# Attention scores of two units in one TensorE operation, in four PSUM banks; transposes share one bank, dense products have two

## The chip, the cores and the metric

The kernel runs on 8 cores of one Trainium2 chip. Each core computes half of one of the four sequences (2048 tokens). The metric is the device time in microseconds of the slowest core, from one execution; the table below has the median of three. The instruction names are those of the profile: PE is TensorE, PEld its weight load, DVE VectorE, ACT ScalarE, POOL GpSimd, SP SyncE.

## The reference, cut to what matters

One decoder layer with two branches:

```
h   = x @ W_in + b_in                  # -> q | k | v | z | gate_a | gate_g
y_a = sliding_window_attention(q, k, v, sinks) @ W_branch_attn
y_g = spatial_gating(gelu(z)) @ W_branch_gmlp
mix = sigmoid(gate_a) * y_a + sigmoid(gate_g) * y_g
x   = LayerNorm(alpha * x + mix @ W_out)
x   = LayerNorm(alpha * x + relu(x @ W_up)^2 @ W_down)
```

The attention has 16 query heads and 4 key/value heads of 64 elements, blocks of 128 queries and a window of 128 keys. Each query sees keys of its own block and the one before, under a mask. The softmax has one extra term per head (the sink):

```
scores = einsum('bnqhgd,bnshd->bnhgqs', qb, k_band) * scale
m = max(max(scores), sink);  p = exp(scores - m)
denom = sum(p) + exp(sink - m)
out = einsum('bnhgqs,bnshd->bnqhgd', p / denom, v_band)
```

## The kernel before, in words

**Groups and stages.** A core works through its 2048 tokens in two groups of 1024 (`group(g, ...)`, NB = 8 blocks). A group runs the gating branch, the key/value projection, the attention stage, the output projection, and the MLP. In the trace the attention stages lie at about 105 to 217 us and 603 to 714 us.

**Order.** Operations are recorded with `P.op(engine, function, reads, writes)` in program order; buffers carry the dependencies, and the eight PSUM banks are eight such buffers (`B_ps[0..7]`): whoever writes a bank waits for the readers of what was in it. `schedule` (line 95) then orders each engine's list before anything runs. It is a greedy list scheduler. It looks at the next few recorded operations of every engine (16 on PE, 12 on DVE, 8 on ACT, 6 on POOL) and takes the one that can start first, with 0.06 us added for each place it would jump. The durations it counts with are written by hand (`.cost`). On the chip each engine then runs its list in this order, and waits where a dependency isn't met.

**The attention stage.** There are 32 units per group, `(th, hk, b)`: a half of the group, a key/value head, a block of 128 queries. A unit passes through six functions, one step of the loop apart:

- S, `att_S(t)` (line 948): four matmuls with 64 rows each (two row halves of the array, `p_`, times two query halves, `sub`) into banks 0 and 1. Then on DVE two operations that add the mask and take the row maximum (line 969), and a small one for the negative maximum; on ACT two exponentials. For the last of four units POOL forms the sink terms (line 985).
- T, `att_T` (line 990): six transposes of the probabilities into bank 2 or 3 in turn, then a copy to SBUF by DVE or ACT (`either`).
- V, `att_V` (line 1009): eight matmuls with the values into bank 4.
- C, `att_C` (line 1026): on DVE the denominator, its reciprocal, and the product into `ablk`, from bank 4.
- A, `att_A` (line 1039): after each fourth unit eight transposes of `ablk` into bank 2 or 3 (the same turn as T), then a copy into `attnT`.

Between them stand the dense units D: eight matmuls of 128x512 (`mm8`, line 457) into the next bank of the list `[5, 6, 7]`, then an evacuation by ACT (the tanh of a gate), DVE (a branch product) or either (a query projection). There are 8 query, 32 gMLP and 16 attention-gate units in the list. The loop has 37 steps, and `per = len(dense + gas[:6]) / NT` hands out 46 of the units over them, 1.24 per step:

```python
att_C(t - 4)
att_S(t)
...                      # first half of this step's dense units
att_T(t - 2)
att_A(t - 5)
...                      # second half of them
att_V(t - 3)
```

After the loop the rest of the dense units follows with all eight banks. `load_ln(0)` loads the LayerNorm rows over `ablk` and the masks when the last A has read them.

**Weights** come through a ring of six slots of 1 MB: POOL issues the next load when a slot has been released.

Of the kernel before, what the change touches and what calls it, by code (L numbers as in the profile page):

```python
# [9 lines left out]
ALU = mybir.AluOpType  # L10
# [7 lines left out]
NB = 8  # L18
# [224 lines left out]
def build_program():  # L243
# [24 lines left out]
    with contextlib.ExitStack() as st:  # L268
# [3 lines left out]
        P = Prog(nc)  # L272
# [18 lines left out]
        masks = lnf[:, 1024:1792].rearrange("p (a n) -> p a n", a=2)  # L291
# [17 lines left out]
        bes = sb("bes", [128, 3, 32])  # L309
# [44 lines left out]
        def rot(name, n):  # L354
            v = cyc.get(name, 0)
            cyc[name] = (v + 1) % n
            return v
# [3 lines left out]
        def set_banks(banks):  # L361
            pool["banks"] = banks
            pool["i"] = 0
# [27 lines left out]
        def timed(o, cost, table=None):  # L391
            o.cost = cost
            o.table = table
            return o
# [19 lines left out]
        def tt(out, in0, in1, op, R, W, eng="dve"):  # L414
            return timed(P.op(eng, lambda e: e.tensor_tensor(out=out, in0=in0, in1=in1, op=op), reads=R, writes=W), dve_cost(out))  # L415
# [248 lines left out]
        def group(g, prev, bzv_buf):  # L664
# [274 lines left out]
                dense.append([q_] if i < 7 else [q_, rel((g, "q", 0)), rel((g, "q", 1))])  # L939
                dense.append(gbs.pop(0))  # L940
            dense += gbs
            set_banks([5, 6, 7])

            units = [(th, hk, b) for th in range(2) for hk in range(4) for b in range(4)]
            NU = len(units)
# [2 lines left out]
            def att_S(t):  # L948
                th, hk, bb = units[t]
                blk = th * 4 + bb  # L950

                def f(e):
                    r = None
                    for sub in range(2):
                        for p_ in range(2):
                            base = p_ * 64
                            r = e.matmul(ps[:, p_, sub * 192:(sub + 1) * 192],  # L957
                                         lhsT=qT[base:base + 64, th, hk, 2 * bb + sub].rearrange("p c q -> p (c q)"),
                                         rhs=kdT[base:base + 64, hk, blk * 128 + sub * 64:blk * 128 + sub * 64 + 192], start=True, stop=True)
                    return r  # L960
                P.op("pe", f, reads=[B_q[2 * hk][th], B_q[2 * hk + 1][th]] + B_kd[hk], writes=[B_ps[0], B_ps[1]]).cost = 0.37
                ms, bms = h2(2 * rot("ms", 2))
                mi = 1 if (g == 0 and blk == 0) else 0
                ai = (t // 4) % 3
                mx = amx[:, ai, :]
                mk = masks[:, mi, :].rearrange("p (s n) -> p s n", s=2)
                mv = ms.rearrange("p (s r) -> p s r", s=2)[:, :, 0:384].rearrange("p s (a n) -> p s a n", a=2)
                for sub in range(2):
                    o = P.op("dve", (lambda sub: lambda e: e.tensor_tensor_reduce(  # L969
                        out=mv[:, sub], in0=ps[:, 0:2, sub * 192:(sub + 1) * 192], in1=mk[:, sub].unsqueeze(1).broadcast_to([128, 2, 192]),  # L970
                        scale=1.0, scalar=-3.0e38, op0=ALU.add, op1=ALU.max, accum_out=mx[:, 2 * bb + sub:2 * bb + sub + 1]))(sub),
                        reads=[B_ps[0], B_ps[1], C["masks"]], writes=[bms[sub], B_mx[ai][bb][sub]])
                    o.cost = 0.5
                stt(mx[:, 8 + 2 * bb:10 + 2 * bb], mx[:, 2 * bb:2 * bb + 2], -0.125, negsk4[:, hk:hk + 1].broadcast_to([128, 2]), ALU.mult, ALU.min,
                    B_mx[ai][bb] + [C["sinks"]], [B_nm[ai][bb]])
                pt, bslot = h1(4 + rot("P", 3))
                bpt = parts(2, bslot)
                p16 = pt.bitcast(BF16)[:, 0:768].rearrange("p (a n) -> p a n", a=2)
                for sub in range(2):
                    act(p16[:, :, sub * 192:(sub + 1) * 192], mv[:, sub], AF.Exp, [bms[sub], B_nm[ai][bb]], [bpt[sub]],  # L980
                        bias=mx[:, 8 + 2 * bb + sub:9 + 2 * bb + sub], scale=0.125).cost = 0.52
                cx[t].update(p16=p16, bpt=bpt + bslot)
                if bb == 3:
                    bt = bes[:, ai, :]
                    P.op("pool", lambda e: e.tensor_tensor(
                        out=bt[:, 0:16].rearrange("p (b j) -> p b j", b=8), in0=negsink[:, hk * 2:hk * 2 + 2].unsqueeze(1).broadcast_to([128, 8, 2]),
                        in1=mx[:, 8:16].unsqueeze(2).broadcast_to([128, 8, 2]), op=ALU.subtract), reads=B_nm[ai] + [C["sinks"]], writes=[B_bes[ai]])
                    act(bt[:, 16:32], bt[:, 0:16], AF.Exp, [B_bes[ai]], [B_bes[ai]], scale=-1.0)

            def att_T(t):  # L990
                c = cx[t]
                b = 2 + rot("ptb", 2)
                PTp = ps[:, b, :].bitcast(BF16)

                def f(e):
                    r = None
                    for p_ in range(2):
                        for i in range(3):
                            r = e.transpose(out=PTp[:, (p_ * 3 + i) * 128:(p_ * 3 + i + 1) * 128], in_=c["p16"][:, p_, i * 128:(i + 1) * 128],  # L999
                                            identity=identb[:])  # L1000
                    return r
                timed(P.op("pe", f, reads=c["bpt"] + [C["ident"]], writes=[B_ps[b]]), 0.34)
                pts, bpts = h1(7 + rot("PT", 2))
                pv = pts.bitcast(BF16)[:, 0:768]
                c["pts"] = pv.rearrange("p (a i q) -> p a i q", a=2, i=3)
                c["bpts"] = bpts
                either(pv, PTp[:, 0:768], [B_ps[b]], bpts)

            def att_V(t):
                th, hk, bb = units[t]  # L1010
                blk = th * 4 + bb
                c = cx[t]
                Ov = ps[:, 4, 0:512].rearrange("p (j w) -> p j w", w=128)

                def f(e):
                    r = None
                    for sub in range(2):
                        for p_ in range(2):
                            out = Ov[:, 2 * sub + p_, 0:65]
                            e.matmul(out, lhsT=c["pts"][:, p_, 2 * sub, :], rhs=Vaug[:, blk + sub, hk, 0:65], start=True, stop=False)  # L1020
                            r = e.matmul(out, lhsT=c["pts"][:, p_, 1, :], rhs=(Vhi if sub else Vlo)[:, blk, hk, 0:65], start=False, stop=True)  # L1021
                    return r
                timed(P.op("pe", f, reads=c["bpts"] + [B_V[blk], B_V[blk + 1], B_V[NB + 1], B_vl[blk], B_vh[blk]], writes=[B_ps[4]]), 0.25)
                c["Ov"] = Ov

            def att_C(t):
                th, hk, bb = units[t]
                c = cx[t]
                ai = (t // 4) % 3
                di = t % 2  # L1030
                d = den[:, di, :]
                Ov = c["Ov"]
                tt(d[:, 0:4], Ov[:, :, 64:65].rearrange("p j o -> p (j o)"), bes[:, ai, 16 + bb * 4:20 + bb * 4], ALU.add, [B_ps[4], B_bes[ai]], [B_den[di]])
                P.op("dve", lambda e: e.reciprocal(out=d[:, 4:8], in_=d[:, 0:4]), reads=[B_den[di]], writes=[B_den[di]]).cost = 0.1
                bi = (t // 4) % 2
                tt(ablk[:, bi, bb, :].rearrange("p (j d) -> p j d", j=4), Ov[:, :, 0:64], d[:, 4:8].unsqueeze(2).broadcast_to([128, 4, 64]), ALU.mult,
                   [B_ps[4], B_den[di]], [B_ablk[bi]])

            def att_A(t):
                th, hk, bb = units[t]  # L1040
                if bb != 3:
                    return
                bi = (t // 4) % 2
                b = 2 + rot("ptb", 2)
                AT = ps[:, b, :].bitcast(BF16)

                def f(e):
                    r = None
                    for b4 in range(4):
                        for sub in range(2):  # L1050
                            r = e.transpose(out=AT[:, (2 * b4 + sub) * 128:(2 * b4 + sub + 1) * 128], in_=ablk[:, bi, b4, sub * 128:(sub + 1) * 128],  # L1051
                                            identity=identb[:])
                    return r
                timed(P.op("pe", f, reads=[B_ablk[bi], C["ident"]], writes=[B_ps[b]]), 0.45)
                either(attnT[:, th, 2 * hk:2 * hk + 2, :].rearrange("p c (s q) -> p s c q", s=8), AT.rearrange("p (s c q) -> p s c q", s=8, c=2),
                       [B_ps[b]], [B_at[th]])
# [372 lines left out]
```

How the kernel before makes its waits and increments, by code:

```python
            def run(eng_name, eng, tail=()):  # L199
                known = {}
                for o in prog.ops[eng_name]:
                    need = {}
                    for d in o.deps:
                        k = id(d.ev_sem)
                        if k not in need or need[k][1] < d.ev_val:
                            need[k] = (d.ev_sem, d.ev_val)
                    for k, (s, v) in need.items():
                        if known.get(k, 0) >= v:
                            continue
                        eng.wait_ge(s, v)
                        known[k] = v
                    r = o.fn(eng)
                    if o.dma:
                        rs = r if isinstance(r, (list, tuple)) else [r]
                        assert len(rs) == o.ndma
                        for ins in rs:
                            ins.then_inc(o.ev_sem, 16)
                    elif o.signal:
                        r.then_inc(o.ev_sem, 1)
                for o in tail:
                    eng.wait_ge(o.ev_sem, o.ev_val)
```

## Time and profile before

| | us |
|---|---|
| median of 3 runs | 1023.45 (1023.17 to 1023.72) |
| the profiled execution | 1023.09 |
| its span on the slowest core (core 3), first to last instruction | 1021.6 |
| spans of the eight cores | 1020.1 to 1021.6 |
| PE busy on core 3 | 1008.6 |
| DVE busy | 586.6 |
| ACT busy | 344.3 |
| POOL busy | 101.9 |

Busy time is the time in which at least one instruction of the engine was running. Matmuls overlap in the pipeline, so a busy PE is one that always has a matmul under way. The duration of a matmul in a row is from its start to the modelled end of its results; what it costs the stream is the distance to the next start, or its piece in the chain of work that ended last.

### The profile page before, as it was taken

The numbers are of one execution on the slowest core, as the hardware profiler recorded it, in microseconds if no ns is written. First come the engines' busy times: TensorE is split into PE (matmuls) and PEld (weight loads), VectorE is DVE, ScalarE is ACT, GpSimd is POOL, SyncE is SP. The second block draws the span as 40 slices with busy tenths as digits, with TensorE's granted clock in tenths as the row PEclk, the third lists the DMA queues.
The fourth block names the chain that finished last, engine by engine and source line by source line (L and its number), as shares of the span: only waits on it lengthen the run. The fifth ranks groups of instructions, "written<-read, shape, count | busy, mean of one in ns | idle before, by whom it ended". The sixth has DMA issues, their size and how long they took to land.

```text
span 1021.6 us, 17073 instructions; the slowest of 8 cores (1020.1 to 1021.6 us)
## 1 busy us (share of the span) xinstructions
PE 1008.6 (99%) x5918; PEld 495.3 (48%) x5918; DVE 586.6 (57%) x1255; ACT 344.3 (34%) x539; POOL 101.9 (10%) x160
## 2 busy tenths in 40 slices
PE   8999999999999999999999999999999999999996
PEld 3456555554444444444444645555444444444443
DVE  3866788846785312344576738886496842134354
ACT  0356554531324200331124655444132430023221
POOL 4210000000110000001123000000010100010013
PEclk9999999999999999999999999999999999999999
DMA  9996143253687902953198322543266564087022
GB/s 158 190 174 114 32 76 62 43 145 74 132 145 150 156 5 41 164 84 84 82 172 148 66 42 43 88 69 72 85 144 125 84 126 80 1 125 123 1 83 83
DMA packets 20630, 98.85 MB, mean 97 GB/s; under 512 B 2369, under 2 KB 3265, under 8 KB 12098
## 3 DMA queue, kind: packets, MB, share of 16 engines
q0 software_dynamic: 13200, 73.14, 43.8%
q1 hardware_dynamic: 7346, 24.61, 7.0%
q8 instruction: 49, 0.80, 0.3%
q14 instruction: 35, 0.29, 0.1%
HBM read 162.50 MB, written 8.39 MB: 167 GB/s over the span
## 4 chain that ended last, share of the span: by engine, by line
PE 95%; DMA 3%; POOL 1%; DVE 0%; issue 0%; DVEq 0%; POOLq 0%
PE ps L457 64%; PE ps L1228 21%; DMA ring<-wst 3%; PE ps L999 2%; PE ps L957 2%; PE ps L857 1%; PE ps L1020 1%; PE ps L1021 1%; PE ps L1145 1%; PE ps L1051 1%; PE ps L785 1%; PE ps L1241 1%; POOL xT_s L549 0%; POOL ring L549 0%; DVE scr L418 0%
## 5 line engine op out<-in xcount | busy, mean ns | idle before, releaser
L457 PE MATMUL ps<-reg,ring 128*128 128x512 bf16 x1536 | 344.9, 379 | 0.0
L457 PE MATMUL ps<-xT_s,ring 128*128 128x512 bf16 x1104 | 251.2, 377 | 0.4 <-DMA ring<-wst 0.4
L457 PEld LDWEIGHTS ps<-reg,ring 128*128 128x128 bf16 x1536 | 147.4, 98 | 175.7 <-issue 4.4
L1228 PE MATMUL ps<-ring,reg 128*128 128x512 bf16 x992 | 214.8, 379 | 0.0
L429 ACT ACTIVATE scr<-ps 128x512 f32<-128x512 f32 x128 | 76.5, 598 | 259.2 <-PE ps L457 254.7
L457 PEld LDWEIGHTS ps<-xT_s,ring 128*128 128x128 bf16 x1104 | 102.6, 98 | 116.8 <-issue 6.3
L1228 PEld LDWEIGHTS ps<-ring,reg 128*128 128x128 bf16 x992 | 97.1, 98 | 117.0
L418 DVE SCALAR_TENSOR_TENSOR reg<-ps,scr 128x512 bf16<-128x512 f32 x128 | 88.5, 691 | 111.2 <-ACT scr L429 111.0
L429 ACT ACTIVATE scr<-scr,amx 128x384 bf16<-128x384 f32 x128 | 71.6, 609 | 64.3 <-DVE amx L418 56.2
L969 DVE CUSTOM_DVE_ANT_1 scr<-ps,lnbuf 128x384 f32<-128x384 f32 x128 | 69.3, 546 | 29.6 <-PE ps L957 29.0
L485 POOL DMA_DIRECT2D ring<-wst x62 | 34.6, 562 | 424.7 <-PE ps L457 169.6
L418 DVE SCALAR_TENSOR_TENSOR reg<-reg,ps 128x1024 f32<-128x1024 f32 x16 | 19.5, 1222 | 90.5 <-PE ps L1228 90.5
L429 ACT ACTIVATE scr<-ps,hgate 128x512 f32<-128x512 f32 x64 | 43.7, 683 | 77.0 <-PE ps L457 75.9
L418 DVE SCALAR_TENSOR_TENSOR scr<-scr,lst,lnbuf 128x1024 f32<-128x1024 f32 (+1 forms) x47 | 57.8, 1234 | 7.1 <-POOL lst L1296 6.6
L457 PE MATMUL ps<-ring,reg 128*128 128x512 bf16 x256 | 57.9, 379 | 0.0
L652 POOL TENSOR_TENSOR lst<-lst,mhalf 128x1 f32<-128x1 f32 x33 | 24.9, 754 | 221.6 <-DVE lst L423 182.0
L418 DVE SCALAR_TENSOR_TENSOR scr<-scr,ps 128x512 f32<-128x512 f32 x32 | 22.0, 688 | 41.8 <-PE ps L457 41.5
L1292 ACT ACTIVATE scr<-scr,lst 128x1024 f32<-128x1024 f32 x15 | 17.3, 1150 | 85.0 <-DVE lst L423 85.0
L415 DVE TENSOR_TENSOR reg<-scr,reg 128x512 bf16<-128x512 f32 x64 | 42.9, 688 | 2.7
L641 DVE BATCH_NORM_STATS2 lst<-scr 128x6 f32<-128x512 f32 x64 | 41.5, 683 | 3.2 <-ACT scr L429 1.6
L457 PEld LDWEIGHTS ps<-ring,reg 128*128 128x128 bf16 x256 | 25.1, 98 | 30.2
L438 DVE COPY scr<-ps 128x768 bf16<-128x768 bf16 x60 | 33.2, 553 | 6.4 <-PE ps L999 5.1
(103 smaller groups left out, 812.5 us busy)
## 6 DMA issues: line engine op xcount, KB each, us to landing
ring<-wst POOLq DMA_DIRECT2D x62, 1024.0 KB, 10.8
regK<-x SPq DMA_DIRECT2D x16, 512.0 KB, 6.3
y<-scr SPq DMA_DIRECT2D x15, 512.0 KB, 2.6
lnbuf<-lnrep SPq DMA_DIRECT2D x4, 1024.0 KB, 9.8
xT_s<-xt POOLq DMA_DIRECT2D x2, 1024.0 KB, 21.5
ring<-wz POOLq DMA_DIRECT2D x2, 1024.0 KB, 10.5
xT_s<-xt POOLq DMA_DIRECT2D x7, 256.0 KB, 20.0
ring<-wz POOLq DMA_DIRECT2D x7, 256.0 KB, 15.6
```

Of the source, the lines that this page charges most:

```text
L415: return timed(P.op(eng, lambda e: e.tensor_tensor(out=out, in0=in0, in1=in1, op=op), reads=R, writes=W), dve_cost(out))
L418: return timed(P.op("dve", lambda e: e.scalar_tensor_tensor(out=out, in0=in0, scalar=scalar, in1=in1, op0=op0, op1=op1), reads=R, writes=W ...
L429: return timed(P.op("act", lambda e: e.activation(out=out, in_=in_, func=func, bias=bias, scale=scale), reads=R, writes=W), act_cost(out), ...
L438: o.alt = (lambda e: e.tensor_copy(out=out, in_=in_), 0.07 + width(out) / 1850.0)
L457: r = e.matmul(out, lhsT=a, rhs=b, start=(k == 0), stop=(k == 7))
L485: timed(P.op("pool", (lambda dst, src: lambda e: e.dma_start(out=dst, in_=src))(dst, src), writes=[new], dma=True, chan=ring_chan[s]), 6.7)
L641: timed(P.op("dve", (lambda h: lambda e: e.bn_stats(out=t[:, h * 6:h * 6 + 6], in_=src[:, h * 512:(h + 1) * 512]))(h), reads=R, writes=[hb ...
L652: ahead(timed(P.op("pool", lambda e: e.tensor_tensor(out=t[:, 15:16], in0=t[:, 14:15], in1=mhalf[:, 0:1], op=ALU.pow), reads=[b, pv, C["mh ...
L957: r = e.matmul(ps[:, p_, sub * 192:(sub + 1) * 192], lhsT=qT[base:base + 64, th, hk, 2 * bb + sub].rearrange("p c q -> p (c q)"), rhs=kdT[ ...
L969: o = P.op("dve", (lambda sub: lambda e: e.tensor_tensor_reduce(out=mv[:, sub], in0=ps[:, 0:2, sub * 192:(sub + 1) * 192], in1=mk[:, sub]. ...
L999: r = e.transpose(out=PTp[:, (p_ * 3 + i) * 128:(p_ * 3 + i + 1) * 128], in_=c["p16"][:, p_, i * 128:(i + 1) * 128], identity=identb[:])
L1228: r = e.matmul(ps[:, b2 + half, :], lhsT=hreg[fi // 8][:, th, fi % 8, bb * 128:(bb + 1) * 128], rhs=wd[quarter][:, fi % 4, half * 512:(hal ...
```

## The change

The scores of an even unit and of the odd unit after it are computed in one PE operation of eight matmuls, recorded where the even unit's scores stood. They go to banks 0 to 3 (two per unit); the operations on DVE and ACT stay one set per unit, at their old places in the program, and read their own two banks. The transposes T and A, which took turns in banks 2 and 3, now all use bank 4. V's results move from bank 4 to bank 5. The dense units of the stage have banks 6 and 7 in turn in place of 5, 6 and 7.

```diff
-            set_banks([5, 6, 7])
+            set_banks([6, 7])
...
             def att_S(t):
                 th, hk, bb = units[t]
                 blk = th * 4 + bb
-                def f(e):
-                    r = None
-                    for sub in range(2):
-                        for p_ in range(2):
-                            base = p_ * 64
-                            r = e.matmul(ps[:, p_, sub * 192:(sub + 1) * 192],
...
-                P.op("pe", f, reads=[B_q[2 * hk][th], B_q[2 * hk + 1][th]] + B_kd[hk], writes=[B_ps[0], B_ps[1]]).cost = 0.37
+                sb0 = 2 * (t % 2)
+                if t % 2 == 0:
+                    def f(e):
+                        r = None
+                        for i in range(2):
+                            for sub in range(2):
+                                for p_ in range(2):
+                                    base = p_ * 64
+                                    k0 = (blk + i) * 128 + sub * 64
+                                    r = e.matmul(ps[:, 2 * i + p_, sub * 192:(sub + 1) * 192],
+                                                 lhsT=qT[base:base + 64, th, hk, 2 * (bb + i) + sub].rearrange("p c q -> p (c q)"),
+                                                 rhs=kdT[base:base + 64, hk, k0:k0 + 192], start=True, stop=True)
+                        return r
+                    P.op("pe", f, reads=[B_q[2 * hk][th], B_q[2 * hk + 1][th]] + B_kd[hk], writes=B_ps[0:4]).cost = 0.53
...
-                        out=mv[:, sub], in0=ps[:, 0:2, sub * 192:(sub + 1) * 192], in1=mk[:, sub].unsqueeze(1).broadcast_to([128, 2, 192]),
+                        out=mv[:, sub], in0=ps[:, sb0:sb0 + 2, sub * 192:(sub + 1) * 192], in1=mk[:, sub].unsqueeze(1).broadcast_to([128, 2, 192]),
...
-                        reads=[B_ps[0], B_ps[1], C["masks"]], writes=[bms[sub], B_mx[ai][bb][sub]])
+                        reads=[B_ps[sb0], B_ps[sb0 + 1], C["masks"]], writes=[bms[sub], B_mx[ai][bb][sub]])
...
             def att_T(t):
                 c = cx[t]
-                b = 2 + rot("ptb", 2)
+                b = 4
...
             def att_V(t):
-                Ov = ps[:, 4, 0:512].rearrange("p (j w) -> p j w", w=128)
+                Ov = ps[:, 5, 0:512].rearrange("p (j w) -> p j w", w=128)
...
             def att_A(t):
-                b = 2 + rot("ptb", 2)
+                b = 4
```

## Rows read from the trace of the kernel before

**Rows 1.** The page: busy time of each engine, and the chain that ended last.

```profile
PE 1008.6 (99%) x5918; PEld 495.3 (48%) x5918; DVE 586.6 (57%) x1255; ACT 344.3 (34%) x539; POOL 101.9 (10%) x160
...
PE 95%; DMA 3%; POOL 1%; DVE 0%; issue 0%; DVEq 0%; POOLq 0%
```

**Rows 2.** Waits of PE, whole span: us in total, times, longest.

```profile
PE ps L566 <- DVE mhalf L582: 2.2, 1, 2.2
PE ps L457 <- DMA ring<-wst: 0.4, 1, 0.4
PE ps L717 <- DMA ring<-wz: 0.4, 1, 0.4
```

**Rows 3.** Busy time by stretch, inside the first attention stage.

```profile
core 3: us, PE busy (x) PEld busy (x) DVE busy (x) ACT busy (x) POOL busy (x), PEclk, DMA share, GB/s
...
150.00:172.00 22.00, 22.00 (x220) 12.67 (x217) 18.18 (x68) 10.97 (x21) 0.98 (x3) 1.00 0.53 88
```

**Rows 4.** The score matmuls' line, whole span: duration min/median/max in ns.

```profile
L957 PE MATMUL ps<-regK,reg x256: 242/248/253, 105.3 to 699.2; 64*128 64x192 bf16 x128
```

**Rows 5.** Chain that ended last, 163 to 172 us: start, length, what.

```profile
165.63 0.03 PE ps L1020
...
165.88 0.27 PE ps L957 x4
166.15 1.83 PE ps L457 x8
167.98 0.34 PE ps L999 x6
168.31 0.45 PE ps L1051 x8
168.76 0.13 PE ps L1020
168.89 0.03 PE ps L1021
```

**Rows 6.** The chain, 700 to 716 us, after the last scores of the second group.

```profile
704.62 0.03 PE ps L1021
704.65 1.73 PE ps L457 x8
```

**Rows 7.** PE in order of time, a window that ends inside one unit's scores.

```profile
152.91 0.26 PE L957 MATMUL ps<-regK,reg 64*128 64x192 bf16 x2
```

**Rows 8.** PE in order of time, a window over the same scores whole.

```profile
152.91 0.34 PE L957 MATMUL ps<-regK,reg 64*128 64x192 bf16 x4
153.18 0.39 PE L457 MATMUL ps<-xT_s,ring 128*128 128x512 bf16 x1
```

**Rows 9.** All engines in order of time, 164.9 to 171.2 us: start, length.

```profile
167.82 0.50 PE L999 MATMUL ps<-identb,scr 128*128 128x128 bf16 x6
...
168.13 0.42 DVE L415 TENSOR_TENSOR lnbuf<-ps,den 128x256 bf16<-128x256 f32 x1
168.15 0.61 PE L1051 MATMUL ps<-identb,lnbuf 128*128 128x128 bf16 x8
...
168.47 0.68 DVE L418 SCALAR_TENSOR_TENSOR reg<-scr,ps 128x512 f32<-128x512 f32 x1
...
169.07 0.55 DVE L438 COPY scr<-ps 128x768 bf16<-128x768 bf16 x1
...
169.31 1.90 PE L457 MATMUL ps<-xT_s,ring 128*128 128x512 bf16 x8
169.31 1.00 ACT L435 ACTIVATE reg<-ps 128x1024 bf16<-128x1024 bf16 x1
```

**Rows 10.** Groups by line, 105 to 225 us: busy us, mean ns, idle before.

```profile
L969 DVE CUSTOM_DVE_ANT_1 scr<-ps,lnbuf 128x384 f32<-128x384 f32 x64 | 34.7, 546 | 14.0 <-PE ps L957 13.7
L438 DVE COPY scr<-ps 128x768 bf16<-128x768 bf16 x30 | 16.6, 553 | 3.2 <-PE ps L999 2.5
L415 DVE TENSOR_TENSOR lnbuf<-ps,den 128x256 bf16<-128x256 f32 x32 | 13.5, 421 | 0.4
L1034 DVE RECIPROCAL den<-den 128x4 f32<-128x4 f32 x32 | 5.6, 174 | 0.9
L418 DVE SCALAR_TENSOR_TENSOR amx<-amx,negsk 128x2 f32<-128x2 f32 x32 | 5.0, 158 | 2.2 <-DVE den L1034 0.5
L415 DVE TENSOR_TENSOR den<-ps,bes 128x4 f32<-128x4 f32 x32 | 5.0, 156 | 5.5 <-PE ps L1021 4.9 <-ACT bes L429 0.6
```

**Rows 11.** The tile lnbuf: LayerNorm row loads, and their first reader.

```profile
L418 DVE SCALAR_TENSOR_TENSOR scr<-scr,lst,lnbuf x47: 744/1279/1286, 246.5 to 1016.1; 128x1024 f32<-128x1024 f32 x43, 128x512 f32<-128x512 f32 x4
...
L447 SPq DMA_DIRECT2D lnbuf<-lnrep x4: 328/328/328, 217.5 to 809.9; - x4
```

More of the change, by code:

```diff
@@ L950, in att_S @@
                 blk = th * 4 + bb
-                def f(e):
-                    r = None
-                    for sub in range(2):
-                        for p_ in range(2):
-                            base = p_ * 64
-                            r = e.matmul(ps[:, p_, sub * 192:(sub + 1) * 192],
-                                         lhsT=qT[base:base + 64, th, hk, 2 * bb + sub].rearrange("p c q -> p (c q)"),
-                                         rhs=kdT[base:base + 64, hk, blk * 128 + sub * 64:blk * 128 + sub * 64 + 192], start=True, stop=True)
-                    return r
-                P.op("pe", f, reads=[B_q[2 * hk][th], B_q[2 * hk + 1][th]] + B_kd[hk], writes=[B_ps[0], B_ps[1]]).cost = 0.37
+                sb0 = 2 * (t % 2)
[12 more added lines that the diff above has]
+                    P.op("pe", f, reads=[B_q[2 * hk][th], B_q[2 * hk + 1][th]] + B_kd[hk], writes=B_ps[0:4]).cost = 0.53
                 ms, bms = h2(2 * rot("ms", 2))
@@ L1022, in f @@
                     return r
-                timed(P.op("pe", f, reads=c["bpts"] + [B_V[blk], B_V[blk + 1], B_V[NB + 1], B_vl[blk], B_vh[blk]], writes=[B_ps[4]]), 0.25)
+                timed(P.op("pe", f, reads=c["bpts"] + [B_V[blk], B_V[blk + 1], B_V[NB + 1], B_vl[blk], B_vh[blk]], writes=[B_ps[5]]), 0.25)
                 c["Ov"] = Ov
@@ L1032, in att_C @@
                 Ov = c["Ov"]
-                tt(d[:, 0:4], Ov[:, :, 64:65].rearrange("p j o -> p (j o)"), bes[:, ai, 16 + bb * 4:20 + bb * 4], ALU.add, [B_ps[4], B_bes[ai]], [B_den[di]])
+                tt(d[:, 0:4], Ov[:, :, 64:65].rearrange("p j o -> p (j o)"), bes[:, ai, 16 + bb * 4:20 + bb * 4], ALU.add, [B_ps[5], B_bes[ai]], [B_den[di]])
                 P.op("dve", lambda e: e.reciprocal(out=d[:, 4:8], in_=d[:, 0:4]), reads=[B_den[di]], writes=[B_den[di]]).cost = 0.1
@@ L1036, in att_C @@
                 tt(ablk[:, bi, bb, :].rearrange("p (j d) -> p j d", j=4), Ov[:, :, 0:64], d[:, 4:8].unsqueeze(2).broadcast_to([128, 4, 64]), ALU.mult,
-                   [B_ps[4], B_den[di]], [B_ablk[bi]])
+                   [B_ps[5], B_den[di]], [B_ablk[bi]])
             def att_A(t):
```

## The prediction

> **What bounds the kernel now.** I read the page first. PE is busy for 1008.6 of 1021.6 us, and the chain that ended last is PE for 95% [rows 1]. Then the waits of PE over the whole span: three, the longest 2.2 us, the two on transfers 0.4 us each [rows 2]. So nothing that shortens another engine's work can help, and PE time that is taken out of the stream comes back in full, unless PE then starts to wait. The view by stretches says who would make it wait: between 150 and 172 us PE is busy all 22 us and DVE 18.18, which is 83%; ACT has 50% [rows 3]. DVE is the second limit of this stage.
>
> The chain shows what an operation costs the stream, since its pieces follow each other without gaps. One unit's scores take 0.27 us, and the dense unit behind them takes 1.83 [rows 5] where a dense unit that doesn't follow scores takes 1.73 [rows 6]. So scores cost 0.27 + 0.10 = 0.37 us. Of the 0.27 only part is work: the first two matmuls start together and end 0.26 after the start, all four end 0.34 after it [rows 7, 8], so the second pair adds 0.08 to 0.09. (192 columns at the pace of a dense matmul, 1.73 / 8 = 0.216 for 512, would be 0.081.) The rest, some 0.10 ahead of the first pair and 0.10 behind the last, is the price of going from full-height to half-height matmuls and back.
>
> **The change part by part.**
>
> *Scores in pairs.* There are 256 score matmuls, four per unit: 64 units, 32 pairs [rows 4]. A pair of units cost 2 x 0.37 = 0.74. Merged, the switch there and back is paid once, and two more pairs of matmuls follow: 0.37 + 2 x 0.09 = 0.55. That saves 0.19 us per pair, 32 x 0.19 = 6.1 us. Bounds: at 0.08 per pair of matmuls the saving is 0.21 x 32 = 6.7. At the other end the second unit's matmuls, in two other banks, pay the whole 0.37 again, and nothing is saved. I take 0.09: the third pair stands to the second as the second to the first, and going from bank 0 to bank 1 is already inside each pair.
>
> *The odd unit's scores come a step earlier.* What moves is four matmuls, no transfer. Its mask operations on DVE can then start before its own step; its exponentials and POOL's sink terms depend on these and only gain room. The next pair's scores have to wait until four mask operations have read banks 0 to 3, and two steps lie between. This I cost at nothing. POOL's queue also holds the ring loads behind the sink terms; they would be late if those were, but PE waited for the ring 0.4 us in all [rows 2].
>
> *V in bank 5 instead of 4*: one bank before and after, nothing.
>
> *T and A share bank 4.* Now T(t+1), or an A, cannot start until the copy of the one before has left the bank. The slow case in the trace: T starts at 167.82, its results are there at 168.32; DVE is in a product of C (0.42) and a branch evacuation (0.68), the copy runs at 169.07 for 0.55 and ends at 169.62, 1.30 after the results. Right behind that T stands an A, done at 168.76, copied by ACT until 170.31, 1.55 later [rows 9]. The Trainium skill (Perfetto Trace Analysis, Optimizing Tensor Performance) asks that independent matmul groups rotate through different PSUM banks, so that one's evacuation overlaps the next one's matmuls; read strictly it gives PE idle time here, and by it the time would be that of the first rival below. The trace agrees that A used the second bank this way. What covers the wait now is other PE work: a V takes eight pieces of 0.03, 0.24 [rows 5], and a D 1.73 [rows 6]; together 1.97, more than 1.30 or 1.55 and the tenth or so of signalling. Per four units there are four T and one A, five gaps to fill; 46 dense units over 37 steps are 1.24 per step, five per four units. So there is one D for each gap, and the order is made with the dependency known: A goes behind a D instead of behind its T. If a D is missing in a gap, PE idles about 1.30 - 0.24 = 1.06 us.
>
> *Two dense banks.* A D has to wait for the evacuation of the D before last. In between lie at least one whole D (1.73) and mostly T, V or scores too; a branch evacuation takes 0.68 and the copy that was held up above was done 1.30 after its results [rows 9]. Covered, cost nothing; a D directly after a D, with an evacuation that starts over 1 us late, is where it would show.
>
> *The shorter step and DVE.* A step with one D and no scores is now 0.34 + 0.24 + 1.73 = 2.31 us on PE [rows 5, 6], a step with the merged scores 2.86; before, each was 2.68. DVE needs per unit 2 x 0.546 + 0.553 + 0.421 + 0.174 + 0.158 + 0.156 = 2.55 us [rows 10], without evacuations of dense units. It can't follow the short step, and catches up in the long one and in steps with a second D. How near the edge this is already: once in the chain a V piece took 0.13 instead of 0.03 [rows 5]. It waited for C's product on bank 4, which ended at 168.13 + 0.42 = 168.55 [rows 9]. V stands in PE's queue, so the scores and dense units behind it waited as well. Below, such waits cost nothing more than now (the order is made anew, and may even lose this one). From above, each of the 32 short steps lacks 2.55 - 2.31 = 0.24, 7.7 us in all. I take the value near the wait that the row shows, 0.10: if it comes once per four units, 16 x 0.10 = 1.6 us; half of that, 0.8, since the mask operations can now be done ahead.
>
> *Behind the stage.* The LayerNorm rows are loaded when the last A has read its tile: issued at 217.5, first read at 246.5 [rows 11]. An A that comes one D later (1.73) finds 29 us of room. The dense units after the loop take all eight banks as before.
>
> **The sum.** The profiled execution took 1023.09 us (span 1021.6 and 1.5 around it). 1023.09 - 6.1 + 0.8 = 1017.8. The median of the runs lies 0.36 above the profiled execution, so I forecast 1018.2 us against 1023.45, about 0.5% less. With the bounds of the terms alone: 1023.45 - 6.7 = 1016.7 to 1023.45 - 6.1 + 7.7 = 1025.0.
>
> **The rivals.**
>
> *The single transpose bank stalls PE (slower).* Place: T, A, T around each fourth unit, 16 times. If the order keeps A right behind T, PE idles for T's copy less a V, 1.06, and the next T may wait for A's copy: 1.55 less V and scores (0.24 + 0.55), 0.76. 16 x (1.06 + 0.76) = 29 us in full; with half of the gaps filled 14.6, so 1023.45 - 6.1 + 14.6 = 1032. It decides at 6.1 / 16 = 0.38 per A. For it: the slow case shows a copy held up by two DVE operations, and DVE is at 83%. Against it: five D for five gaps, and a scheduler that sees the bank as taken. Chance 0.10.
>
> *DVE becomes the bound (about the same).* The short steps cost their 0.24 in most of the 32 cases, and the gain goes: 7.7 at most gives 1025.0, three quarters of it 1023.1. For it: the 0.13 piece, and 2.55 against 2.31. Against it: over two steps PE takes 5.17 us and DVE 5.10, each fourth step or so has a second D, and the copies of T can go to ACT, which is half idle. Chance 0.12.
>
> *The merge saves nothing.* The second unit's matmuls pay the switch again because of their banks or their number: 1023.4. For it only that no row shows eight in a row. Against it the even distance of the two pairs that there are. Chance 0.05.
>
> **How the numbers follow.** The forecast has 0.73. It gives faster. The second and third rival, 0.17 together, end within 0.2%; the first, 0.10, is slower. 0.2%, about 2.0 us, is roughly what a measurement of this kernel can tell from no change. The forecast's own range is 1016.7 to 1020. The range for 8 in 10 begins at 1016.5, just below the bound of the saving with no new wait (0.03 left out), and reaches to 1023.0, into the second rival up to three quarters of its price; the rest of the two middle rivals (0.07) and the slower one (0.10) lie outside.
>
> **What would show it.** In the chain of the changed kernel, scores as one piece of eight, 0.45 us long (0.27 + 0.18), and 1.83 behind it only every second step; 32 such pieces. If the piece is over 0.55 long, the third rival is at work. Each A stands behind a D or a V, no longer directly behind T. In the waits of PE, or as longer first pieces of T, A or V in the chain, the new stalls: I expect under 2 us in all over both stages. Waits of A and T on the copies mean the first rival; waits of V on C's product, or of dense units on DVE, the second. DVE's share between 150 and 172 us should rise from 83% to about 85%. The prediction is wrong if the two attention stages, from the first scores to the last A, are not some 2.5 us shorter each, or if time is lost after them, where nothing was changed.

## The result, and the profile after

The changed kernel takes 1015.96 us (median of 4 runs, 1015.61 to 1016.77) against 1023.34 for the kernel before (median of 4); the ratio is 0.9929, 95% interval 0.9917 to 0.9941. It is faster by 7.4 us, 0.7%. The forecast was 1018.2 with a range from 1016.5 to 1023.0, so the direction and the mechanism of the gain were right, and the gain was larger than the range allowed. Times here are of executions in which all eight cores had a granted clock of 0.99 or more; in five others, of two of these kernels, one die fell as low as 0.82 and the time rose to as much as 1224 us.

Core 3 is read here, as before; its span is 1013.6 us. (The slowest core of this execution, core 0, waited 1.9 us for a transfer in the first microseconds, and 110 of its 5918 matmul records are missing, which would look like waits.) The waits of PE, answering [rows 2]:

```profile
PE ps L566 <- DVE mhalf L582: 2.2, 1, 2.2
PE ps L717 <- DMA ring<-wz: 0.6, 1, 0.6
```

No wait has appeared in this list: both are in the start phase. (The list leaves out waits under 0.15 us. The chain has one V piece, at 192.98, of 0.19 us in place of 0.03; in the kernel before one took 0.13.) The chain that ended last, answering [rows 5]; scores are now line 960, T 1002, A 1054, V 1023 and 1024:

```profile
128.39 1.73 PE ps L457 x8
130.12 0.45 PE ps L1054 x8
130.56 0.03 PE ps L1023
...
130.80 0.44 PE ps L960 x8
131.24 1.83 PE ps L457 x8
133.07 0.34 PE ps L1002 x6
```

Eight score matmuls are one piece of 0.44 us, where four were 0.27, and the dense unit behind them takes 1.83 as before. So four more matmuls cost 0.17. A (line 1054) stands behind a dense unit, in all 16 cases; in the kernel before 14 of the 16 stood directly behind a T. Each of the 78 gaps between two users of bank 4 in a stage has a dense unit in it. The score matmuls are as many as before [rows 4]:

```profile
L960 PE MATMUL ps<-regK,reg x256: 242/243/253, 104.5 to 689.4; 64*128 64x192 bf16 x128
```

Between 150 and 172 us, answering [rows 3], DVE is busy 18.01 of 22 us (82%, it was 83%) and ACT 12.71 (58%, it was 50%):

```profile
150.00:172.00 22.00, 22.00 (x216) 12.84 (x214) 18.01 (x65) 12.71 (x23) 0.78 (x2) 1.00 0.46 80
```

The groups by line say what moved to ACT: copies of T. First the kernel before over its whole span, then the changed one (these two rows are of its core 0; core 3 has the same counts):

```profile
L438 DVE COPY scr<-ps 128x768 bf16<-128x768 bf16 x60 | 33.2, 553 | 6.4 <-PE ps L999 5.1
L435 ACT ACTIVATE scr<-ps 128x768 bf16<-128x768 bf16 x4 | 3.2, 812 | 6.3 <-PE ps L999 6.3
```

```profile
L438 DVE COPY scr<-ps 128x768 bf16<-128x768 bf16 x46 | 25.5, 553 | 12.9 <-PE ps L1002 12.8
L435 ACT ACTIVATE scr<-ps 128x768 bf16<-128x768 bf16 x18 | 14.6, 810 | 9.6 <-PE ps L1002 8.8
```

Where the 7.4 us came from is read from the start times of PE's matmuls in the traces. "Stage" is from the first scores of a group to the first transposes behind its output projection; the same dense units lie in between in every kernel here. "End" is from the start of the last matmul to the end of the span. The medians of the eight cores stand here, from the profiled execution of each kernel; in the two kernels of this table the cores agree within 0.01 us.

| us | stage, group 1 | stage, group 2 | end | median time |
|---|---|---|---|---|
| before | 156.75 | 156.62 | 10.04 | 1023.34 |
| changed | 153.42 | 153.20 | 9.67 | 1015.96 |
| difference | -3.33 | -3.42 | -0.37 | -7.38 |

The two stages give 6.75 us and the end 0.37. The rest of PE's time, from the first group's stage to the second's, changed by 0.03. What is left, 0.2, is the scatter of the start, where the cores reach their first scores between 101.7 and 104.0 us after their first matmul.

### The profile page after: what moved, and what is told of

Its sections match the earlier page's. It is cut to its first block, busy times and chain, and to the rows that moved or that the text cites. A ratio compares the mean times of both kernels' runs of the same rounds, so it can differ in the third digit from the quotient of the medians.

```text
span 1015.2 us, 16918 instructions; the slowest of 8 cores (1013.0 to 1015.2 us)
## 1 busy us (share of the span) xinstructions
PE 993.6 (98%) x5808; PEld 494.7 (49%) x5918; DVE 579.7 (57%) x1237; ACT 354.8 (35%) x557; POOL 101.0 (10%) x160
## 4 chain that ended last, share of the span: by engine, by line
PE 94%; DMA 3%; issue 1%; POOL 1%; DVE 0%; ACT 0%; DVEq 0%; POOLq 0%; ACTq 0%
PE ps L457 64%; PE ps L1231 21%; DMA ring<-wst 3%; PE ps L1002 2%; PE ps L857 1%; PE ps L960 1%; PE ps L1023 1%; PE ps L1024 1%; PE ps L1054 1%; PE ps L1148 1%; PE ps L785 1%; PE ps L1244 1%; POOL xT_s L549 0%; POOL ring L549 0%; ACT reg L435 0%
## 5 line engine op out<-in xcount | busy, mean ns | idle before, releaser
L457 PE MATMUL ps<-reg,ring 128*128 128x512 bf16 x1494 | 340.7, 379 | 3.1 <-DVE den L415 1.0
L457 PE MATMUL ps<-xT_s,ring 128*128 128x512 bf16 (+1 forms) x1066 | 245.6, 377 | 3.4 <-issue 1.6
L1295 ACT ACTIVATE scr<-scr,lst 128x1024 f32<-128x1024 f32 x15 | 17.2, 1148 | 85.0 <-DVE lst L423 85.0
L429 ACT ACTIVATE reg<-ps,bcol_s 128x512 bf16<-128x512 f32 x32 | 21.7, 685 | 37.1 <-PE ps L457 37.0
```

The source lines that it names most:

```text
L429: return timed(P.op("act", lambda e: e.activation(out=out, in_=in_, func=func, bias=bias, scale=scale), reads=R, writes=W), act_cost(out), ...
L457: r = e.matmul(out, lhsT=a, rhs=b, start=(k == 0), stop=(k == 7))
L1295: timed(P.op("act", lambda e: e.activation(out=sqs, in_=r2, func=AF.Square, bias=t[:, 1:2], scale=1.0, accum_out=t[:, 2:3]), reads=br2 + [ ...
```

## The experiments

Theory: merging the scores of two units saves two passes from full-height to half-height matmuls and back, 0.21 us for each of 32 pairs; the new bank plan neither costs nor gives anything, because the order puts a dense unit between any two users of the transpose bank; and the 0.37 us at the end have nothing to do with either. Rivals: the new banks themselves removed waits; or they cost waits that the merge more than paid for; or the shared bank would be harmless in any order; or DVE is at its limit and only luck in the order saved the gain. All runs but the first are single executions, on two chips; they are compared by the length of their stages, in which the cores of a kernel agree within 0.01 to 0.24 us.

**The banks without the merge.**

```diff
-                if t % 2 == 0:
-                    def f(e):
...
+                def f(e):                       # four matmuls per unit again
+                    ...
+                            r = e.matmul(ps[:, sb0 + p_, sub * 192:(sub + 1) * 192],
+                P.op("pe", f, reads=..., writes=[B_ps[sb0], B_ps[sb0 + 1]]).cost = 0.37
```

> The new banks without the merge: each unit's four score matmuls are an operation of their own again, in banks 0 and 1 or 2 and 3 in turn; transposes share bank 4, V has 5, dense units 6 and 7. Theory (the gain is the merge, 0.21 us for each of 32 pairs, and the bank plan neither costs nor gives anything): each attention stage, from the first scores to the last A, stays at 111.7 to 111.8 us, within 0.3, and the time is within 1 us of the kernel before. Rival 1 (the freed second pair of score banks removes waits of the kernel before, which is why the gain came out above the forecast): the stages are 0.3 us or more shorter each, the time 1022.7 or less. Rival 2 (one transpose bank and two dense banks cost waits that the merge more than paid for): the stages are 1 us or more longer.

Measured: 1022.99 us against 1023.62 for the kernel before on the same chip (medians of nine executions each), ratio 0.9997 (95% interval 0.9986 to 1.0007). The stages are 156.69 and 156.67 us, 0.06 shorter and 0.05 longer than before; the end is 9.67, as short as in the changed kernel, so the 0.37 us don't come from the merge. In the stages the bank plan alone gives nothing and costs nothing, with one transpose bank and two dense ones. Against this kernel the changed one's program differs by the merge alone (the order is made anew for each; 14 copies of T are on ACT here, 18 there): 3.27 + 3.47 = 6.74 us, 0.211 per pair. Rivals 1 and 2 fall.

**Each unit's scores twice, without a switch between.**

```diff
-                    for sub in range(2):
+                    for sub in (0, 1, 0, 1):
...                      # the cost that the scheduler counts goes from 0.37 to 0.53
```

> The kernel before with each unit's four score matmuls issued twice into the same two banks, eight matmuls without a switch between them (the second four compute the same again). Theory (the price of scores is the switch, 0.21, plus 0.0825 per pair of matmuls, whichever bank they go to): the piece in the chain grows from 0.27 to 0.436, and 64 times 0.165 is 10.6 us more, 1033.9. Rival A (0.09 per pair, as the prediction had it): 11.5 us more, 1034.9. Rival B (the third and fourth pair are only that cheap because they go to other banks): the piece is longer than 0.47, over 13 us more.

Measured: 1033.02 us. The stages are 162.13 and 161.92, 5.38 and 5.30 longer; 10.68 / 64 = 0.167 us for two more pairs of matmuls. The time alone, of one execution, could not tell theory from rival A; the stages, expected 10.6 or 11.5 longer, can. The chain:

```profile
165.52 0.44 PE ps L957 x8
165.96 1.83 PE ps L457 x8
```

The same 0.44 as in the changed kernel, here in two banks instead of four. A pair costs 0.083 us, and going to another bank costs nothing that these rows show. This is the lower bound of the prediction (0.08), not the 0.09 that it took.

**The order as if there were still two transpose banks.** The scheduler sees two buffers in turn; then every user of bank 4 gets the true dependency on the copy of the one before it.

```diff
         self.schedule()
+        turn = [o for o in self.ops["pe"] if o in self.shared]
+        for a, b in zip(turn, turn[1:]):
+            b.deps.add(self.shared[a])
...
-                timed(P.op("pe", f, ..., writes=[B_ps[b]]), 0.34)
+                o = timed(P.op("pe", f, ..., writes=[B_turn[rot("ptb", 2)]]), 0.34)
+                P.shared[o] = either(pv, PTp[:, 0:768], ...)
...                      # the same for A
```

> The changed kernel, with the instruction order made as if the transposes still had two banks: in 14 of 16 cases A stands directly behind a T again, and on the chip waits for that T's copy, since both use bank 4. Theory (the shared bank is free only because the order puts a dense unit into each gap): each of the 14 waits about 1.0 us (copies end 0.95 us after the transposes in the median, and the signal takes 0.1), so the stages are 7 us longer each and the time about 1030. Rival (the bank would be free in time anyway): less than 2 us more in all.

Measured: 1032.73 us; the stages are 161.90 and 161.96, 8.48 and 8.76 longer than in the changed kernel. The waits of PE, where A is line 1062 and T's copy on DVE line 444:

```profile
PE ps L1062 <- DVE scr L444: 14.6, 14, 1.5
```

14 waits, as many as A's behind a T, of 1.04 us each in the mean, as expected. The stages lost more, 8.5 and 8.8 us where 7 had been expected. By the start times of core 3's matmuls each of the 14 costs the stream 1.20 us (16.8 of the 17.2): besides the wait, an A that starts after a standstill takes 0.61 us in the chain where it took 0.45 before. One of them in the chain: the copy, which stood behind a mask operation on DVE, ends at 156.38, and A starts.

```profile
155.42 0.30 DVE scr L978
155.72 0.09 issue
155.81 0.09 DVE amx L978
155.90 0.48 DVE scr L444
156.38 0.14 issue
156.51 0.61 PE ps L1062 x8
```

So the shared bank is free by the order alone. With A behind T as in the old order the changed kernel is 10.5 us longer in the stages than the kernel before: the first rival of the prediction, at 1.20 per A, of which 1.04 is the wait that it had figured at 1.06, and well over its turning point of 0.38. Its other half, 0.76 for the T after each A, did not come.

**The other split: two transpose banks, one dense bank.**

```diff
-            set_banks([6, 7])
+            set_banks([7])
...                      # in att_T and in att_A:
-                b = 4
+                b = (4, 6)[rot("ptb", 2)]
```

> The merge with the other split of the last four banks: transposes in banks 4 and 6 in turn, V in 5, dense units in bank 7 alone. Theory (two dense banks are needed, one transpose bank is enough): a dense unit's evacuation ends 1.1 to 1.2 us after it, and mostly only a T and a V (0.58 us) or scores as well (1.1 us) lie before the next one, so each of some 46 units per group waits 0.1 to 0.7 us: 10 to 25 us longer per stage, time 1040 to 1065. Rival (dense units are covered by one bank too, the bank plan doesn't matter): within 3 us of the changed kernel.

Measured: 1040.31 us; the stages are 11.35 and 12.05 us longer than in the changed kernel. That is the low end of what was expected. The waits are where they were expected, at dense units (line 457), for the tanh on ACT and for DVE; the two largest rows:

```profile
PE ps L457 <- ACT scr L429: 5.0, 15, 0.4
PE ps L457 <- DVE den L415: 4.7, 11, 0.8
```

These rows hold 9.7 of the 23.4 us, since they count only the standstill. By the start times of core 3's matmuls 59 dense units start late, by 21 us in all. Of the last four banks it is the dense units that need the second one.

**Fewer dense units in the loop**, in both kernels:

```diff
-            per = len(dense + gas[:6]) / NT
+            per = 36 / NT
```

> The kernel before with 36 instead of 46 dense units handed out over the 37 steps of the loop (the rest follows behind it). Theory (with two transpose banks a gap without a dense unit costs little; what is left is that DVE gets behind): 0 to 3 us more. Rival (DVE is the bound of the stage as soon as PE has less to do): 5 us or more.

> The same for the changed kernel: 36 dense units over 37 steps for 40 gaps in the one transpose bank. Theory (a dense unit in each gap is what hides the copy): in about one gap per four units only a V and scores stand between two transposes, 0.24 + 0.55 against the 1.05 us that copy and signal take, so 16 waits of some 0.3 us, and the loss is 4 to 8 us, at least 3 more than for the kernel before with the same hand-out. Rival (bank 4 is not near its limit): the same loss as the kernel before, within 1 us.

Measured: 1022.96 us for the kernel before so changed, stages 0.14 and 0.54 longer; 1019.69 for the changed one, stages 2.47 and 1.82 longer. The loss is 4.3 against 0.7 us, 3.6 more, the size that the theory gave. The chain of the second shows a T that starts after the copy of the T before it:

```profile
145.52 0.35 PE ps L1002 x6
...
146.39 0.48 DVE scr L438
146.87 0.14 issue
147.00 0.49 PE ps L1002 x6
147.50 1.73 PE ps L457 x8
```

Elsewhere in the same stretch the chain runs over DVE's mask operations and an exponential to a T, which is DVE getting behind, not the bank. The start times of core 3's matmuls divide the loss: operations start late in 20 places, by 4.7 us in all (0.2 in the changed kernel). In ten of them, 2.4 us, a T is released by the copy of the T before it, eight times in one of the twelve gaps that have no dense unit; no T is late in the kernel before with the same hand-out. So the theory's waits are there, ten instead of 16, and are about half of the loss; the other places wait for other work on DVE and ACT, exponentials and products of C among it.

**Copies of T on DVE alone.**

```diff
-                either(pv, PTp[:, 0:768], [B_ps[b]], bpts)
+                cp(pv, PTp[:, 0:768], [B_ps[b]], bpts)
```

> The changed kernel with all copies of T on DVE; the order may no longer put some of them on ACT, where it had put 18 more instructions than before. Theory (PE has no new waits because these copies moved, but DVE has room left): each stage at most 1.5 us longer, time 1016 to 1019. Rival (DVE was at its limit and the move to ACT is what saved the gain): each stage 2.5 us or more longer, the gain of 7 mostly gone.

Measured: 1017.47 us, stages 1.22 and 0.71 longer than in the changed kernel. By the start times of core 3's matmuls six dense units start late behind DVE, 1.8 us in all, and two V's, 0.4. DVE has room, but not much: without ACT's help 1.9 of the 6.75 us would be lost.

**50 more instructions on DVE.** One-element fills beside the products of the first MLP, where DVE has time:

```diff
+        pad = sb("pad", [128, 64])
+        padn = {"n": 50}
...                      # o is the product of relu and its square
+                if padn["n"] > 0:
+                    padn["n"] -= 1
+                    o.fn = (lambda g_, i_: lambda e: (e.memset(pad[:, i_:i_ + 1], 0.0), g_(e))[1])(o.fn, padn["n"])
```

> The changed kernel with 50 one-element fills on DVE added in the MLP, so that DVE has as many instructions ahead of the last ones as in the kernel before. Theory (0.37 us of the gain lies behind the last matmul, where DVE of the kernel before stood for 0.42 us with nothing to wait for, because a new block of its instruction stream began there): the stretch from the last matmul to the end is 10.04 us again instead of 9.67, the attention stages unchanged. Rival (the end is shorter because of the order or the banks): it stays at 9.67.

Measured: 1016.14 us, stages 153.41 and 153.27, end 10.04. DVE in order of time at the end of the kernel before, of the changed one, and of this one:

```profile
1012.63 0.29 DVE L1278 BATCH_NORM_AGGREGATE lst<-fin 128x2 f32<-128x30 f32 x1
1013.40 0.15 DVE L423 TENSOR_SCALAR lst<-lst 128x1 f32<-128x1 f32 x1 [0.48 <-DVE lst L1278]
```

```profile
1005.08 0.29 DVE L1281 BATCH_NORM_AGGREGATE lst<-fin 128x2 f32<-128x30 f32 x1
1005.48 0.15 DVE L423 TENSOR_SCALAR lst<-lst 128x1 f32<-128x1 f32 x1
```

```profile
1005.00 0.29 DVE L1286 BATCH_NORM_AGGREGATE lst<-fin 128x2 f32<-128x30 f32 x1
1005.77 0.15 DVE L423 TENSOR_SCALAR lst<-lst 128x1 f32<-128x1 f32 x1 [0.48 <-DVE lst L1286]
```

The gap of 0.48 us between the same two instructions is there, gone, and back with DVE's instruction count. The time itself, 0.2 us above the changed kernel's median, is too coarse to show it; the end, the same within 0.01 us on all eight cores, does. The 0.37 us at the end are a matter of where these instructions lie in DVE's stream, not of scores or banks.

No experiment points to a version that beats both kernels: PE waits for next to nothing in the changed stages (0.2 us, one V), and each undoing or shifting of the bank plan, the order or the copies was slower than the changed kernel.

## Why the prediction missed

The likeliest case was the right one, and its mechanism is shown. Three sizes were off, all to the same side: 0.6, 0.8 and 0.4 of the 2.2 us between the forecast and the median. The other 0.4 is scatter of the starts and rounding.

- **Scores in pairs**: 0.19 per pair, 6.1 us, was to be 0.211 and 6.74. The step that mis-sized it is the choice of 0.09 for a further pair of matmuls between bounds of 0.08 and 0.09 that rows rounded to 0.01 allowed; it is 0.083. The 0.6 us lay within the bounds.
- **The shorter step and DVE**: this is the largest miss of the sum. 0.8 us of new waits was put into it; next to none came (one V of 0.19 us in the chain, where one of 0.13 stood before; the stages shrank by 6.75, the merge alone gives 6.74). The prediction knew that copies of T could go to ACT, but used this only against a rival, not for the term. It is what happened to 14 copies, and with all of them on DVE 1.9 us are lost, at dense units and V's that wait for DVE: the waits that the term meant. DVE's share fell by a point where a rise to 85% was forecast.
- **The end of the kernel**: the sum had no term for it, and the range's lower end, 1016.5, stood on the saving with no new wait and nothing else. This is the step by which the range failed: it put what is not edited at nothing without a reason. The new order left DVE with 50 fewer instructions (18 operations and 32 semaphore waits), and with that 0.37 us at the end were gone. It is not the whole of the miss: with the 0.37 given back the median would be 1016.33, still 0.17 below the range. The rest is scatter of the starts, one to two microseconds from core to core, for which the lower end had left 0.2.

With the measured terms the sum closes: 1023.09 - 6.75 - 0.03 - 0.37 = 1015.94, against a median of 1015.96. That it closes to 0.02 is luck, since it starts from one execution; from the median of four before, 1023.34, it gives 1016.19.

What held: the switch at 0.10 on either side, paid once per pair (0.44 and then 1.83 in the chain); earlier scores for the odd unit at no cost; five dense units for five gaps in the transpose bank, with A behind a dense unit; two dense banks covered, as the run with one shows from the other side; V's new bank and the later LayerNorm rows at nothing. Of the rivals, the single transpose bank did not stall PE, but the run with the old order shows that its danger was real, at 1.20 us per A; DVE did not become the bound; the merge did not come to nothing.

## What to carry to other kernels

Where PE never waits, price each change of matmul shape in the chain, since the piece behind a short operation can hold as much of its cost as its own piece (0.10 of 0.37 here), and put operations of the rarer shape together. One bank for a kind of result is enough if other PE work that is longer than the evacuation stands between two uses and the order is made with that dependency known. Here that held for the transposes and not for the dense units, and the same bank plan under an order made for two transpose banks lost 17 us. Give a range some room for what a reordering moves far from the edit, here 0.37 us at the very end.

## What had not been expected of the hardware

The gap at the end goes with a position in DVE's stream. Count DVE's records in a trace from 0, semaphore waits included. In the traces of ten kernels of this study the last aggregate is record number 2617 in two (the kernel before, and the one with 50 fills), and the gap to the next operation is 0.48 us in both; in the other eight, with numbers from 2516 to 2615, it is 0.10 to 0.11. An 8192-byte transfer of the queue that the page calls "instruction" starts 0.6 us after the gap in the kernel before (at 1014.04). The kernel with 2615, the one with doubled scores, has the same delay two records later: its record 2619 starts 0.41 us after 2618, against 0.04 between the same two instructions in the changed kernel. There it costs nothing, since it falls under an operation of 0.74 us. The streams of the other seven end before record 2619; so in all three that have it, the step to it is 0.37 us too long, whatever instruction it is, and in all three such a transfer follows.

Nor is it the only such place. Between records 300 and 2500 there are six numbers at which the shortest step of the ten kernels is 0.37 to 0.43 us: 827, 1083, 1211, 1339, 2235 and 2363. Each lies a multiple of 128 records from 2619. That a new block of the instruction stream begins at these places is argued from this, not shown.
